# Bias of the prompt heads: skewed over 32 rows in DRAM in place of a full spread over 128 rows

## The edit

Each head's row is copied to DRAM with 32 shifts in place of 128, over its whole length, in one transfer for two heads (4 in all, at the end of every second tile of the delta rule). The other shifts are had at load: a block of 32 partitions reads the same 32 rows from a column 32 further on. So a step's bias comes in 8 transfers of 32 partitions by two heads, in place of 4 of 128 partitions by one head.

```diff
+SKEW = 32
+LB_SKEW = LB_FULL + LB_WIN - SKEW + 1
...
-            def spread_bias(k):
-                i, part, off, m, to = k // 8, k // 2 % 4, *((0, TP, 0), (LB_FULL, 640, TP))[k % 2]
-                rows, toeplitz = spread
-                src = bass.AP(rows.tensor, 2 * i * (LB_FULL + LB_WIN) + off + P - 1 - part * C, [[LB_FULL + LB_WIN, 2], [-1, C], [1, m]])
-                sp.dma_start(toeplitz[2 * i:2 * i + 2, blk(part), to:to + m], src).then_inc(rows_spread, 16)
+            def skew_bias(k):
+                rows, skewed = spread
+                src = bass.AP(rows.tensor, 2 * k * (LB_FULL + LB_WIN) + SKEW - 1, [[LB_FULL + LB_WIN, 2], [-1, SKEW], [1, LB_SKEW]])
+                sp.dma_start(skewed[2 * k:2 * k + 2, :, :], src).then_inc(rows_spread, 16)
...
-                    if step % 2:
-                        spread_bias(step // 2 - RING // 2)
...
+                if t % 2:
+                    skew_bias(t // 2)
...
-            for k in range(PIECES - RING // 2, PIECES):
-                spread_bias(k)
-            sp.wait_ge(rows_spread, 16 * PIECES)
+            sp.wait_ge(rows_spread, 16 * (NSA_HEADS // 2))
...
-                for g in range(2):
-                    for dst, off, n in ((rfull[:, slot, g, :], 0, TP), (rwin[:, slot, g, :], TP, 640)):
-                        sp.dma_start(dst, toeplitz[r + g * GQ, :, off:off + n]).then_inc(loads[slot], 16)
+                for part in range(P // SKEW):
+                    rows = slice(part * SKEW, (part + 1) * SKEW)
+                    for dst, off, n in ((rfull, 0, TP), (rwin, LB_FULL, 640)):
+                        at = off + P - (part + 1) * SKEW
+                        src = skewed[r:r + GQ + 1:GQ, :, at:at + n].rearrange("g p n -> p g n")
+                        sp.dma_start(dst[rows, slot, :, :], src).then_inc(loads[slot], 16)
...
-                    pe.wait_ge(loads[n % 2], 80 * (n // 2 + 1))
+                    pe.wait_ge(loads[n % 2], 144 * (n // 2 + 1))
...
-                    dve.wait_ge(loads[slot], 80 * (r // 2 + 1))
+                    dve.wait_ge(loads[slot], 144 * (r // 2 + 1))
...
-    toeplitz = dram("toeplitz", [NSA_HEADS, P, TP + 640])
+    skewed = dram("bias_skewed", [NSA_HEADS, SKEW, LB_SKEW])
```

More of the change, by code:

```diff
@@ L683, in delta_rule @@
     B = P // C
-    PAIRS, PH, PIECES = 2, GH // 2, 32
+    PAIRS, PH = 2, GH // 2
     with ExitStack() as ctx:
@@ L1542, in _, with sparse @@
                 normalize(t)
-def sparse(nc, t, u, kv, toeplitz, ident, by_token, out, gdn, spill, kvp, space, pages, kct, vc_past, past_space, early):
+def sparse(nc, t, u, kv, skewed, ident, by_token, out, gdn, spill, kvp, space, pages, kct, vc_past, past_space, early):
     NC = TP // L_CMP
@@ L3051, in decoder_layer @@
                 delta_rule(nc, t, u, by_tile, by_token, ones, ident, norm_g[:, 0:1], branches[:, 2], o["gdn_p"], o["gdn_s"],
-                           (rows, toeplitz), pages, kct, vc, branches[:, 1], spill[0], kv, kvp, early, at)
-                sparse(nc, t, u, kv, toeplitz, ident, by_token, branches[:, 0], branches[:, 2], spill[1], kvp, at + 4 * 4 * W, pages, kct, vc,
+                           (rows, skewed), pages, kct, vc, branches[:, 1], spill[0], kv, kvp, early, at)
+                sparse(nc, t, u, kv, skewed, ident, by_token, branches[:, 0], branches[:, 2], spill[1], kvp, at + 4 * 4 * W, pages, kct, vc,
                        past_space, early)
```

## What the kernel has to compute

```python
def head_bias(rel_bias, rel):
    b = rel_bias[t5_bucket(rel)].astype(F32)
    ...
def nsa_cmp_slc(q, q_pos, kc, vc, c_end, ksb, vsb, rel_bias):
    ...
    s_c = jnp.einsum('bqgrd,bngd->bgrqn', q, kc).astype(F32) * scale + head_bias(rel_bias, rel_c)
    ...
    s_s = jnp.einsum('bqgrd,bgqkd->bgrqk', q, ks).astype(F32) * scale + bias_s
    ...
def nsa_window(q, q_pos, k, v, k_pos, rel_bias):
    ...
    s = jnp.einsum('bnqgrd,bnkgd->bngrqk', q, k).astype(F32) * (NSA_DH ** -0.5) + head_bias(rel_bias, rel)
```

## Where the time went without the edit

| what | before |
|---|---|
| time, median of 3 runs | 2,770.36 us |
| span of the profiled execution | 2,765.6 us |
| TensorE matmul busy | 2,623.4 us (95%) |
| VectorE / ScalarE / GpSimd busy | 1,292.0 / 859.8 / 701.6 us |
| HBM read / written | 245.94 / 51.93 MB |
| DMA `toeplitz<-bias_rows` | 16 of 256.0 KB, 16 of 160.0 KB, issued 796.5 to 1,008.5 us |
| DMA `nsa_bias_full<-toeplitz`, `nsa_bias_win<-toeplitz` | 8 of 512.0 KB, 8 of 320.0 KB |
| first score matmul of the prompt heads (timeline) | starts at 1,073.95 us |

### Profiler output for the unedited kernel

The page is one execution under the profiler, slowest core; times in us unless marked ns, Lnnn a source line. Parts: engine busy times, 40 slices in busy tenths (PEclk is TensorE's granted clock), DMA queues, the critical chain, the costliest instruction groups (busy, mean ns, idle before and its releaser), DMA issues. The chain is left out here.

```text
span 2765.6 us, 53441 instructions
## 1 busy us (share of the span) xinstructions
PE 2623.4 (95%) x22226; PEld 2432.9 (88%) x22226; DVE 1292.0 (47%) x2186; ACT 859.8 (31%) x1606; POOL 701.6 (25%) x554
## 2 busy tenths in 40 slices
PE   8999999999888896999979999999999999999997
PEld 7999999998867774666678999988999999999996
DVE  6999989413134346556543443243233324224233
ACT  5333111112223334777743132043221120220222
POOL 2222222223144331122115224101522222222222
PEclk9999999999968897999999999999999999999998
DMA  5122363332286636445235441152111111111112
GB/s 189 47 69 55 101 108 93 94 93 78 71 281 217 217 126 222 138 150 166 93 144 180 134 162 47 61 198 92 46 46 47 46 46 46 45 42 45 46 46 71
DMA packets 149348, 290.38 MB, mean 105 GB/s; under 512 B 28356, under 2 KB 97160, under 8 KB 146354
## 3 DMA queue, kind: packets, MB, share of 16 engines
q1 hardware_dynamic: 137586, 255.49, 29.2%
q0 software_dynamic: 11520, 31.47, 3.6%
HBM read 245.94 MB, written 51.93 MB: 108 GB/s over the span
## 5 line engine op out<-in xcount | busy, mean ns | idle before, releaser
L147 POOL TENSOR_TENSOR mlp_w_low<-mlp_w_raw,mlp_w_high 128x1024 fp32r<-128x1024 f32 x72 | 173.6, 2411 | 649.4 <-ACT mlp_w_high L143 649.4
L373 PE MATMUL in_psum<-x_high,in_w_high 128*128 128x352 f32 x1416 | 266.1, 330 | 21.4 <-DVE x_low L568 11.4
L147 POOL TENSOR_TENSOR in_w_low<-in_w_raw,in_w_high 128x1024 fp32r<-128x1024 f32 x59 | 147.3, 2497 | 545.4 <-ACT in_w_high L143 545.4
L143 ACT ACTIVATE mlp_w_high<-mlp_w_raw 128x1024 fp32r<-128x1024 f32 x72 | 76.4, 1061 | 621.5 <-PE mlp_psum L2893 621.5
L2893 PE MATMUL mlp_psum<-mlp_in,mlp_w_high 128*128 128x352 f32 x1536 | 264.9, 324 | 0.0
L373 PEld LDWEIGHTS in_psum<-x_high,in_w_high 128*128 128x128 f32 x1416 | 236.9, 191 | 29.6 <-issue 15.1
L373 PE MATMUL in_psum<-x_low,in_w_high 128*128 128x352 f32 x1416 | 259.5, 325 | 0.0
L373 PE MATMUL in_psum<-x_high,in_w_low 128*128 128x352 f32 x1416 | 259.0, 324 | 0.0
L2893 PEld LDWEIGHTS mlp_psum<-mlp_in,mlp_w_high 128*128 128x128 f32 x1536 | 251.2, 189 | 0.2
L373 PEld LDWEIGHTS in_psum<-x_low,in_w_high 128*128 128x128 f32 x1416 | 235.5, 190 | 0.0
L373 PEld LDWEIGHTS in_psum<-x_high,in_w_low 128*128 128x128 f32 x1416 | 234.7, 189 | 0.0
(11 more groups left out here) (496 smaller groups left out, 4430.0 us busy)
## 6 DMA issues: line engine op xcount, KB each, us to landing
mlp_w_raw<-in_w_mlp SPq DMA_DIRECT2D x64, 512.0 KB, 3.5
in_w_raw<-in_w_in SPq DMA_DIRECT2D x59, 512.0 KB, 4.2
gdnp_page_ring<-in_cache_cmp POOLq DMA_DIRECT2D x128, 128.0 KB, 5.0
gdnp_page_ring<-in_cache_cmp SPq DMA_DIRECT2D x128, 128.0 KB, 5.5
u_scratch<-stage SPq DMA_DIRECT2D x28, 528.0 KB, 5.2
aux<-u_scratch SPq DMA_DIRECT2D x24, 528.0 KB, 4.0
nsa_ring<-in_cache_slc SPq DMA_DIRECT2D x90, 128.0 KB, 4.0
nsa_ring<-in_cache_slc POOLq DMA_DIRECT2D x70, 128.0 KB, 3.6
```

Source lines behind the costliest of these rows:

```text
L143: act.activation(self.high[:, i % 2, 0:k * P], self.raw[:, i % 2, 0:k * P], ACT.Copy).then_inc(self.rounded, 1)
L147: self.nc.gpsimd.tensor_tensor(self.low[:, i % 2, 0:k * P], self.raw[:, i % 2, 0:k * P], self.high[:, i % 2, 0:k * P].bitcast(F32), ALU.su ...
L373: return mm(psum[:, e % 2, n, 0:WN], w[:, i % 2, c * P:(c + 1) * P], a[:, c, n * WN:(n + 1) * WN], start=x == 0 and c == 0, stop=x == 2 an ...
```

## Expected

It took TensorE, nearly always busy or waiting on short VectorE and ScalarE links, to bound the delta-rule stage, and saturated DMA the sparse stage's start. Terms -5.5 - 1 + 1.3, about -5 us, gave 2,765.4 us, range 2,757 to 2,776 us.

## Measured

The edit saved 0.5% of the run time.

The change makes the kernel faster: 2,755.02 us, the median of 4 runs (2,752.50 to 2,759.83 us), against 2,770.23 us in 4 runs of the kernel before. The ratio is 0.995, with a 95% interval of 0.9938 to 0.9963; that is 10 to 17 us.

The account below looks back on a forecast made before the run.

Parts of the forecast that it names:

- Most of the 7.2 us of page waits go, say 5.5 us.: Delta-rule stage: TensorE's five waits for pages sharing the spread-bias store's queue, 7.2 us, mostly go, saving 5.5 us.
- About 1 us more by the granted clock.: Delta-rule stage: the granted clock, 0.77 in the stretch with the longest waits, has fewer gaps to fall after, saving 1 us.
- 1.3 us lost at the first score, since 8 bias loads in place of 4 arrive later.: Sparse stage, head 0: last bias transfer issued 1.8 us later, landing 1.3 us after the earlier first score matmul.
- The strongest way to a slower kernel: Sparse stage: 32-partition blocks fill slowly, first score 9.4 us late, only 3 us saved before: 2,776.8 us; slower by over 0.2%: 0.20.
- The range: Whole kernel: 2,757 to 2,776 us around 2,765.4 us; chances 0.43 faster by over 0.2%, 0.37 within, 0.20 slower.

## Looking back

### Why the prediction was right in kind and too small

**The main cause.** The store of the spread bias stood on the sync queue, which also brings the pages that TensorE compresses. The store was shortened from 6,656 to 1,889 KB. With the new store alone, and loads of 128 partitions as before, the kernel took 2,755.13 us against 2,768.53 us; with the new loads alone it took 2,772.61 us. So the whole gain is the store's. In the traces the issue of the gate load that follows the stores fell from a median of 5,141 to 332 ns, TensorE's wait for pages from 7.2 us to nothing, and the delta-rule stage from 274.1 to 263.5 us. How the gain divides between pages that come in time, lighter traffic and the granted clock is shown only in part, as said below.

**"Most of the 7.2 us of page waits go, say 5.5 us."** Right in kind: all 7.2 us went. This was also the step that failed, as a size: with the 1 us put on the clock, the prediction gave the shorter store 6.5 us, and with the store alone changed the kernel gained 13.4 us in the medians. I took the wait that carries the pages' name for the price of the store. The price was larger: with no store at all the kernel took 2,750.43 us against 2,767.26 us, and the delta-rule stage 257.5 us, 16.6 us less than before. Nor is the end of that wait a gain by itself. When the full bytes were only cut another way, so that the page waits went, TensorE's idle time in the stage fell by 0.8 us only, since its waits for VectorE grew by 4.8 us and its idle time for which the profile shows no wait by 2.5 us, and the kernel gained 3.5 us in the medians (2,764.31 against 2,767.76 us). With the change, the stage loses 6.7 us of TensorE's idle time (36.6 to 29.9 us) and 3.9 us of its busy time (237.6 to 233.6 us, for the same matmuls).

**"About 1 us more by the granted clock."** Too small, as far as the runs show it. The two traces can't tell: the mean granted clock of the stage is 0.86 in both, so how much of the 3.9 us is the clock's is not settled. But over many executions time and clock go together. In 42 executions of the kernel before, from 2,764.34 us to 2,777.17 us, the time is shorter by some 1.2 us for each 0.001 of the mean granted clock, which has a median of 0.968; in the four of the kernel after the median is 0.9715. So some 4 us of the 15.2 us go with the clock, an estimate from these figures. Without a store the stage's mean granted clock is 0.90, and its matmuls took 10.2 us less than before. What brings the clock down is not shown. A page wait and a fall stand together in the kernel before, in windows of 5 us (length, TensorE busy, granted clock, DMA share, GB/s):

```profile
915.00:920.00 5.00, 4.72 (x97) 1.00 0.84 286
920.00:925.00 5.00, 0.73 (x12) 0.71 0.77 236
925.00:930.00 5.00, 4.40 (x74) 0.50 0.47 155
930.00:935.00 5.00, 5.00 (x86) 0.50 0.67 226
```

After the longest wait (4.27 us, to 924.6 us) the clock stands at 0.50, the 1.2 GHz level, for 10 us, though TensorE is busy again. But after the change it falls as well, at nearly the same places and without a page wait, for 10 us from 925.5 us for one.

**"1.3 us lost at the first score, since 8 bias loads in place of 4 arrive later."** Right for the wait, which is 1.4 us (2.6 and 3.3 us in two other kernels that load in blocks of 32 partitions). The whole cost was larger: the sparse stage from its first matmul to its last score is 4.8 us longer than before (329.9 against 325.1 us), and the new loads with the old store cost the kernel 4.1 us in the medians. Only the head of it, the wait for bias and the stretch before the first score (17.1 to 17.9 us in three executions with blocks, 12.5 to 15.9 us in seven without), is clearly the loads'.

**The strongest way to a slower kernel**, blocks of 32 partitions filling more slowly so that the first score comes 9.4 us later, is real in kind: 252 to 267 GB/s in that stretch with blocks, 321 to 350 GB/s without, at a DMA share of 0.93 to 0.98. It cost some 3 us in that stretch (the difference of the two means) and not 9.4 us.

**The range** ended at 2,757 us and the time is 2,755.02 us. Besides the missing price of the store, one execution of before stood for all: its stage of 274.1 us was 282.3 us in another kernel with the same instructions there. It was also a good one: its mean granted clock of 0.970 lies above the median of 0.968, while the profiled execution after has 0.969, the lowest of its four. At equal granted clocks (0.969, 0.971 and 0.973) the executions after are 7 to 13 us faster than those before. This fits with the medians differing by 15.2 us where the traces differ by 7.4 us.

**What stays open.** With the page waits gone, the full bytes still cost 9 us of the stage against the skewed ones in the same cut (267.5 against 258.6 us). Of this, 4.7 us are longer busy time of TensorE for the same matmuls (231.7 against 227.0 us) and 4.2 us idle time (35.8 against 31.6 us), and no wait for a DMA in the trace bears it. VectorE's 332 instructions took 122.0 us there against 118.0 us, and TensorE waits for VectorE. By which way the traffic brings it about was not separated; the full store on another queue than that of the pages, which would part the shut queue from the traffic, was not run.

### What to carry to other kernels

When a queue carries both bulk stores and loads that an engine consumes soon, look at how long its issues take and how seldom it waits for a free buffer: an issue of 5 us in place of 0.33 us, on a queue that waits 7 us where its twin waits 115, says that the queue is shut, and the wait with the loads' name need not be the bill. Leave the store out once to learn the whole price. Before a layout is made smaller, look at the cut of its transfers as well: here 8 heads outermost in place of 2 took 58 us from a kernel with the same bytes in the same number of transfers.

### What the runs showed of the hardware that was not expected

- **The outermost size of a DRAM-to-DRAM transfer.** 1,664 KB in two transfers with an outermost size of 2 shut the sync queue for 31 us (11.72 us in their own issue, 19.27 us in the next); with an outermost size of 8 the same bytes left the issue of the gate load at 0.49 us at most.
- **Blocks of 32 partitions.** At nearly the same DMA share (0.97 and 0.95), bias loads into 32 partitions at a time brought the stretch to 253 GB/s, those into 128 partitions to 343 GB/s. The Trainium skill, page SBUF — State Buffer, section "Door 1: The DMA port swizzle", says that 32 partitions reach 8 of 16 ports; the trace agrees in direction, in a stretch that other transfers share.
- **Scatter.** With the full store, the same instructions of the delta rule took 274.1 us in one execution, at a mean granted clock of 0.86, and 282.3 us in another, at 0.83; with the skewed store in the same cut they took 263.5, 263.2 and 262.8 us in three kernels.
